# Low weight parts, the gate row's copy and the gate chain's steps placed differently beside the memory keys of a hybrid decoder layer

### What is the reference?

```python
shift, scale, gate = jnp.split(c @ w_ada + b_ada, 3, axis=-1)
h = rms_norm(x, norm_g) * (1.0 + scale) + shift
u = h @ w_in        # m_q, m_k, m_v, m_o, m_z, m_i, m_f, f_q, f_k, f_v, f_z, f_f
qk = silu(causal_depthwise_conv(concat([m_q, m_k]), conv_w, conv_b))   # 4 taps
lf = log_sigmoid(m_f + b_fgate_m); ig = m_i + b_igate
h_m = mlstm_chunkwise(mq, mk, mv, ig, lf)        # cumulative sums and running maxima of the gates
y_m = head_layer_norm(sigmoid(m_o) * h_m) * silu(m_z)
h_f = forgetting_attention(fq, fk, fv, log_sigmoid(f_f + b_fgate_f))
y = concat([y_m, h_f * silu(f_z)]) @ w_out
x = x + gate * y
```

### What was edited?

Low parts whose split stands before or beside the last key unit (n = 31) are all made by GpSimd; before, only those of the memory values' and memory keys' own weights were, and of the others every second one was VectorE's. With four landing places and a ring of ten this moves pieces 17 and 19 (beside n = 19), 21 (n = 23), 23 (n = 27) and 25 (n = 31). The copy of the gate row (128x1024, out of PSUM) goes from VectorE, where it stood ahead of the multiplication of n = 17, to ScalarE, behind the sigmoid of n = 17. Of the gate chain all steps from the carry on come one unit later: carry and gates at n = 23, end row and rows at 25, the columns at the own tokens and the exponents' arguments at 27, the exponentials at 29, the gate columns at 31.

```diff
 def low_engine(n):
     s, piece = LOADS[n]
-    if s[0] == "key" or s == ("group", MV, 0):
+    if split_after(n) < TT + M_HEADS * TB:
         return "gpsimd"
     return ("gpsimd", "vector")[piece % 2]

 CHAIN_AT = {
-    "rows_out": 0, "sums": 2, "softplus": 4, "scan": 4, "carry": 6, "gates": 6, "end_row": 8, "rows": 8, "at_columns": 10,
-    "exponents": 10, "exps": 12, "gcols": 14, "columns": 14,
+    "rows_out": 0, "sums": 2, "softplus": 4, "scan": 4, "carry": 7, "gates": 7, "end_row": 9, "rows": 9, "at_columns": 11,
+    "exponents": 11, "exps": 13, "gcols": 15, "columns": 15,
 }

     @block.scalar
+        def gate_row():
+
+            act.wait_ge(gate_psum, 1)
+            act.activation(gsum, ps[:, NUM_BANK:NUM_BANK + 2, :].rearrange("p b n -> p (b n)"), ACT.Copy).then_inc(gate_ready, 1)
...
             if kind == "key" or kind == "own" and i < QF0:
                 conv_sigmoid(n)
+            if n == GATE_AT:
+                gate_row()

     @block.vector
-        def gate_row():
-
-            dve.wait_ge(gate_psum, 1)
-            dve.tensor_copy(gsum, ps[:, NUM_BANK:NUM_BANK + 2, :].rearrange("p b n -> p (b n)")).then_inc(gate_ready, 1)
...
-            if n == GATE_AT:
-                gate_row()
             if kind == "key" or kind == "own" and i < QF0:
                 activate(n)
```

### What does the profiler show before the change?

The page is one execution under the profiler, slowest core; times in us unless marked ns, Lnnn a source line. Parts: engine busy times, 40 slices in busy tenths (PEclk is TensorE's granted clock), DMA queues, the critical chain, the costliest instruction groups (busy, mean ns, idle before and its releaser), DMA issues.

```text
span 737.5 us, 9226 instructions; the slowest of 8 cores (731.4 to 739.1 us)
## 1 busy us (share of the span) xinstructions
PE 635.7 (86%) x3298; PEld 521.9 (71%) x3298; DVE 424.8 (58%) x748; ACT 306.3 (42%) x576; POOL 273.1 (37%) x263
## 2 busy tenths in 40 slices
PE   0137979899995999898999999999997898989795
PEld 0034748678784788896888887878896687878684
DVE  2686546354687886765341034575365678777524
ACT  1135454412323224454231134453355676677720
POOL 1448265212341111443132145574563434243520
PEclk9999999999997999999999999999999899999998
DMA  8953144355242212566224186674636341513401
GB/s 243 331 159 115 58 129 103 111 160 182 66 135 100 72 52 79 153 174 189 72 85 129 44 174 197 120 186 112 158 138 228 124 171 58 179 51 144 163 38 57
DMA packets 33872, 96.59 MB, mean 131 GB/s; under 512 B 4547, under 2 KB 5955, under 8 KB 30756
## 3 DMA queue, kind: packets, MB, share of 16 engines
q1 hardware_dynamic: 28036, 77.63, 35.3%
q0 software_dynamic: 5792, 18.39, 7.4%
HBM read 76.96 MB, written 19.04 MB: 130 GB/s over the span
## 4 chain that ended last, share of the span: by engine, by line
PE 48%; DVE 21%; DMA 11%; ACT 8%; issue 5%; POOL 4%; SPq 2%; ACTq 0%; DVEq 0%; POOLq 0%
PE ps L666 27%; DVE conv L1254 5%; DMA land<-in_w_groups 4%; PE ps L1783 4%; DMA land<-in_w_tiles 3%; PE ps L1763 3%; PE ps L1833 3%; PE ps L1798 2%; DVE conv L1250 2%; PE ps L639 2%; PE ps L678 2%; POOL ring L385 2%; DVE xb L1196 2%; PE ps L747 2%; DMA xb<-in_xT 1%
## 5 line engine op out<-in xcount | busy, mean ns | idle before, releaser
L666 PE MATMUL ps<-ring,h_first 128*128 128x512 f32 x480 | 122.4, 409 | 18.4 <-issue 8.1
L666 PEld LDWEIGHTS ps<-ring,h_first 128*128 128x128 f32 x480 | 92.1, 194 | 44.9 <-DVE h_first L1204 10.6
L666 PE MATMUL ps<-ring,h_second 128*128 128x512 f32 x480 | 117.0, 397 | 0.0
L666 PEld LDWEIGHTS ps<-ring,h_second 128*128 128x128 f32 x480 | 89.1, 188 | 20.6
L678 PE MATMUL ps<-h_second,ring 128*128 128x256 f32 (+2 forms) x528 | 83.5, 316 | 1.4 <-POOL ring L385 1.3
L678 PEld LDWEIGHTS ps<-h_second,ring 128*128 128x128 f32 x528 | 73.9, 190 | 8.8 <-issue 1.5
L1887 DVE TENSOR_TENSOR probs<-ps,probs 128x512 fp32r<-128x512 f32 x64 | 44.1, 690 | 44.2 <-ACT probs L1994 43.7
L385 POOL TENSOR_TENSOR ring<-land,ring 128x512 fp32r<-128x512 f32 x39 | 55.0, 1420 | 34.2 <-ACT ring L883 34.1
L900 ACT ACTIVATE stag<-ps 128x512 f32<-128x512 f32 x32 | 19.0, 593 | 92.3 <-PE ps L666 90.7
L1994 ACT ACTIVATE probs<-ps 128x512 fp32r<-128x512 f32 x64 | 37.9, 594 | 41.7 <-PE ps L1763 41.6
L1254 DVE SCALAR_TENSOR_TENSOR conv<-ubuf,kept,conv 128x512 f32<-128x512 f32 (+1 forms) x60 | 50.5, 841 | 2.1
(11 more groups left out here) (236 smaller groups left out, 1269.5 us busy)
## 6 DMA issues: line engine op xcount, KB each, us to landing
land<-in_w_tiles SPq DMA_DIRECT2D x48, 256.0 KB, 3.7
ada_land<-in_w_ada SPq DMA_DIRECT2D x8, 1024.0 KB, 21.7
xb<-in_xT SPq DMA_DIRECT2D x16, 512.0 KB, 4.6
land<-in_w_groups SPq DMA_DIRECT2D x32, 256.0 KB, 4.0
pair<-scratch_g SPq DMA_DIRECT2D x8, 1024.0 KB, 6.4
scratch_v_m<-stag POOLq DMA_DIRECT2D x16, 256.0 KB, 3.0
xb<-in_w_ada_gate SPq DMA_DIRECT2D x8, 512.0 KB, 6.7
scratch_k_m<-ubuf POOLq DMA_DIRECT2D x16, 256.0 KB, 2.7
```

The lines of the kernel that those rows point to most:

```text
L666: ins = pe.matmul(bank, tokens(x, k, tok), piece[:, w, :], start=(k == 0 and x == 0 and w == 0), stop=(k == KT - 1 and x == 1))
```

### How long did it take before?

| | before |
|---|---|
| median of 3 runs | 749.36 us (743.28 to 751.58) |
| profiled execution | 741.4 us; cores' spans 731.4 to 739.1 us |
| busy, share of the span | PE 86%, DVE 58%, ACT 42%, POOL 37% |
| chain that ended last | PE 48%, DVE 21%, DMA 11%, ACT 8%, issue 5%, POOL 4% |
| DVE conv L1254 on that chain | 5% |
| low parts on GpSimd (L385) | 39 of 128x512, 55.0 us busy, 1420 ns each |
| low parts on VectorE (L385) | 25 of 128x512, 26.9 us busy, 1080 ns each |

### What was expected?

VectorE's convolutions were taken to bound the key units, TensorE's wait being slack. Gate row copy 0.7, four low parts 2.6 and three moves of 1.3 sum to 7.2 us, partly hidden to 6 to 7: 756 us, range 748 to 763.

### Did it help?

The edit cost 1.2% of the run time.

| | before | after |
|---|---|---|
| median in the comparison of both | 747.49 us (20 runs) | 757.85 us (20 runs) |
| ratio to before, 95% interval | | 1.0116 [1.0073, 1.0158] |
| profiled execution, cores' spans | 731.4 to 739.1 us | 739.0 to 745.1 us |
| low parts on GpSimd, 128x512 into `ring` (L385) | 39, 55.0 us busy | 43, 61.1 us busy |
| VectorE busy, share of the span (page) | 58% | 57% |

The medians are of all 20 launches, the ratio compares only those that no drop of one die's clock had lengthened, so it is not their quotient. Of the five low parts that moved, four are in the row of L385 above; the fifth goes to `ring_more`.

A forecast was written before the change was run, and what follows sets the result against it.

The forecast's parts named there:

- What bounds the key units: From 185 to 291 us the path runs through VectorE's convolutions; TensorE's 8.08 us wait at the carry is no prize.
- The way to the other side: TensorE's stall and half clock lie on slower cores' path: up to 8 us back, 742 us; faster by over 1%: 0.07.
- What GpSimd costs VectorE: VectorE stands while GpSimd subtracts: four low parts beside the fourth unit cost 2.6 us more, three other moves 1.3 each.
- That the low parts' leaving gives VectorE nothing: On VectorE the five low parts take about 0.68 us each inside the sigmoid wait; removing them gives about nothing.
- The gate row's copy: Leaving VectorE, it lets the multiplication begin some 0.3 us earlier; on ScalarE it delays the next convolution by 0.7 us.
- That the last low part would partly hide: Of the 7.2 us sum the last 1.3 may partly hide, one low part being out before the other: 6 to 7.
- Where TensorE's wait goes: Later chain steps turn 8.08 us at the carry into about 5; the rest returns at gate columns or next weight pieces.

### Why was the prediction right, and where its steps missed?

The kernel became 1.16% slower (interval 0.73 to 1.58%), 757.85 us; 756 us was forecast, a range of 748 to 763. That it came so near is partly luck: 756 was the 749.36 us of three launches plus 6 to 7 us, while the medians of 20 launches, 747.49 and 757.85 us, lie 10.4 us apart, of which 6.9 us are explained below. And slower by over 1% had a chance of 0.44, a change within 1% the larger one of 0.49. The main cause is the five low parts that went from VectorE to GpSimd. Moved alone they lengthened the stretch from VectorE's first key instruction to its first own multiplication from 113.8 to 120.4 us (means of eight cores; 120.7 us with the whole change) and gave a ratio of 1.0062 [1.0039, 1.0085]. Put back alone in the changed kernel they returned it to 115.2 us and the time to a ratio of 0.9977 [0.9952, 1.0001].

- **What bounds the key units: right, with a detour left out.** The prediction took VectorE's convolutions for the path from 185 to 291 us and TensorE's wait for slack. At the fourth key unit the chain before leaves them, from 206.9 to 214.8 us, for GpSimd's low parts, a weight load and ScalarE's copy of its high part. The slack is borne out: in the kernel before, on all eight cores, only the first of ScalarE's sixteen copies of a key unit out of PSUM waited for TensorE. With only the chain steps moved, TensorE's wait at the carry fell from 8.08 to 1.96 us, 6.27 us came at the next chain step, and the ratio was 1.000 [0.9952, 1.0047]. No run took the wait away by itself.
- **The way to the other side did not come.** By it, TensorE's wait and the low clock behind it lay on the path, and up to 8 us would come back. In the changed kernel the low clock came twice, behind the waits of 4.26 and 6.31 us: 48 matmuls took 14.0 and 13.9 us instead of 11.4, at a granted clock of 0.79 and 0.81, a mix of its two levels. With the chain steps moved alone the first of them took 13.0 us, and the kernel was as fast as before.
- **What GpSimd costs VectorE: right.** The prediction had VectorE stand while GpSimd subtracts, and 2.6 us for four low parts in a row instead of two. The first step of the convolution beside them went from 3.36 to 5.88 us, and the delay of the units from 0.4 to 3.0 us. It forecast 1.3 us for each single one; the delay grew by 1.2 us at the eighth and at the twelfth key unit. With the same five instructions on GpSimd but 8 columns wide the stretch was 115.3 us: VectorE pays for the time that GpSimd works.
- **The Trainium skill's rule and the trace.** The Trainium skill, page "SBUF — State Buffer", section "Who interferes with whom", says that a VectorE instruction with two SBUF inputs contends with a GpSimd instruction that reads SBUF, that one in a two-port mode contends too, and that the one blocked waits fully instead of sharing. The trace agrees: the gate chain's subtraction with two SBUF inputs took 3.15 us instead of 0.42 us, and the one-input step 5.88 us instead of 0.55 us. That this step ran in a two-port mode is inferred: alone it took 0.41 us for 256 columns and 0.55 us for 512, so 256 more cost it 0.14 us, and the two-input steps 0.27 us (0.48 and 0.75 us). The page also says that an instruction with one SBUF input outside those modes does not contend; in the kernel after such a one, a multiplication of a PSUM tile by a tile in SBUF, took its usual 0.41 us while GpSimd subtracted from 311.6 to 313.3 us, as did all 27 such multiplications beside a subtraction of GpSimd on the eight cores:

```profile
312.02 0.41 DVE L1296 TENSOR_TENSOR own<-ps,conv 128x256 f32<-128x256 f32 x1
```

```profile
311.59 1.67 POOL L385 TENSOR_TENSOR ring<-land,ring 128x512 fp32r<-128x512 f32 x1
```

- **That the low parts' leaving gives VectorE nothing: right for them alone, not beside the moved copy.** They stood in its wait for the sigmoid. Moved alone, the two at the fourth key unit gave nothing: its multiplication came 0.4 us later than before. In the changed kernel it came 0.4 us late as well, but 0.8 us late where only the gate row was moved and 1.1 us where only the low parts were put back, so beside the moved copy some 0.4 to 0.7 us were given back.
- **The gate row's copy: right in kind, a little small.** 0.3 us earlier at its own unit was forecast and measured; 0.7 us later at the next was forecast, 0.8 to 0.9 us measured with the copy moved alone. ScalarE's copy takes 1.01 us and stands ahead of the copy that the next convolution waits for.
- **That the last low part would partly hide: wrong.** The sum was 7.2 us, and 6 to 7 us were forecast because of this. Between the last key unit's multiplication and the first own one the delay grew from 5.2 to 6.9 us, the full price (about 0.3 us of it is the copy of the gate columns, which now stands there). What kept the total at 6.9 us was what the fourth key unit gave back. That the two errors cancel is luck.
- **Where TensorE's wait goes: wrong in place.** About 5 us were forecast at the carry (4.26 measured on core 5, 4.1 to 6.0 on the eight) and the rest at the gate columns or the next weight pieces. It came back two units later, at the step that turns the end of the rows: 6.31 us, for a scan that VectorE makes only after the multiplication of its unit. At the gate columns TensorE had no wait. The time is not touched by this, as the same 6.27 us stand in the kernel with the chain steps moved alone, which is as fast as before.
- **The remainder.** The stretch explains 6.9 us, 0.92% of 747.5, inside the interval of the ratio. The three parts measured one by one add up to 8.0 us (6.6, 0.8 and 0.6), so they overlap by about 1 us. Why the ratio is 1.0116 and not 1.0092 no run settles; in the profiles 1.9 us of the difference lie ahead of the change, where starts scatter by that much anyway. The clocks point to one candidate. Cores that were granted a clock of 0.965 or more took 737.0 us in 25 later launches of the kernel before and 744.2 us in 21 launches of the changed one (medians of 200 and 100 cores), 7.2 us or 0.97% apart, close to the stretch. In 20 of those 21 launches some core was granted less than 0.95; in those 25 none was, and in 4 of 13 other launches of the kernel before one was. Whether the change or the time of the launches lowered the clock is open.

### What carries over to other kernels?

Before work is moved from VectorE to GpSimd, ask what VectorE does at that moment. Where it was elementwise work from and to SBUF on the path, GpSimd's full time (1.3 us for a 128x512 subtraction) was added to VectorE's, while the same subtraction on VectorE took 0.6 to 0.7 us. With all sixteen low parts beside the key units on VectorE, eleven more than before, the kernel was 1.8% faster than before (four launches). And a long wait of TensorE is a prize only where the chain of waits passes through it: an 8 us wait could be moved to another unit without changing the time.

### What did the runs show of the hardware that was not expected?

Beside the key units a VectorE instruction that was held up did not get its turn between two of GpSimd's subtractions. Beside one low part the convolution's first step took 2.13 us, beside two 3.36 us, beside four 5.88 us, against 0.55 us alone; each further one adds all of its 1.3 us. GpSimd's instructions kept their length in the row of four, 1.28 us each. The step beside them is recorded as started 0.5 us ahead of GpSimd's first low part and ended after the last, so the recorded starts do not tell which engine is served first.

It is not so everywhere. In the own units of the changed kernel, on core 5, VectorE made a low part while GpSimd made two others:

```profile
310.72 1.37 DVE L385 TENSOR_TENSOR ring_more<-land,ring_more 128x512 fp32r<-128x512 f32 x1 [0.86 <-ACT ring_more L883]
```

```profile
310.25 1.30 POOL L385 TENSOR_TENSOR ring_more<-land,ring_more 128x512 fp32r<-128x512 f32 x1 [3.04 <-ACT ring_more L883]
311.59 1.67 POOL L385 TENSOR_TENSOR ring<-land,ring 128x512 fp32r<-128x512 f32 x1
```

VectorE's ended 0.5 us after GpSimd's first one and 1.2 us ahead of the second, and the second took 1.67 us instead of 1.29: here GpSimd waited. What decides whose turn it is, no run shows.
